# One-hot selector rows moved into spare columns of the attention mask, and the expert buffers behind them shifted by 128 bytes

### What is the reference?

```python
def expert_block(args):                       # one block of rows of one expert
    xb, e = args
    hid = xb @ w_mlp1[e] + b_mlp1[e]          # 1024 -> 2048
    glu = jnp.minimum(hid[..., ::2], SWIGLU_LIMIT)
    lin = jnp.clip(hid[..., 1::2], -SWIGLU_LIMIT, SWIGLU_LIMIT)
    act = glu * jax.nn.sigmoid(SWIGLU_ALPHA * glu) * (lin + 1.0)
    return act @ w_mlp2[e] + b_mlp2[e]        # 1024 -> 1024
...
y = y * slot_gate[:, None].astype(y.dtype)
out = jax.ops.segment_sum(y, slot_tok, num_segments=n + 1)[:n]
```

### Which lines change?

The selector `pick` no longer has a tile of its own (32 columns, 128 bytes of each partition). It is a view of columns 384 to 415 of the attention mask, in 64 partitions. It is loaded at the same point of the program, by the same transfers. Every expert buffer that lay behind it moves down by 128 bytes: the hidden rows, the activation, the gathered rows `xg`, the turned parts `xT` and `actT`, the bias parts, the sigmoid and the output rows. All of these are multiples of 512 bytes long, so they now start at 32 modulo 512 bytes, where they started at 160. The weight rings `moe.hi` and `moe.lo`, in front of them, stay where they are, at 32 modulo 512. No instruction is added or taken out.

```diff
         at = core.places["experts"] + 8 * E_PARTS * PIECE
         place = lambda name, shape, to: core.nc.alloc_sbuf_tensor_at("expert_" + name, shape, F32, offset=to)
-        self.pick, self.hid, self.act_sb = place("rows_twice", [2 * E, E], at), place("hidden", [P, 2, F], at + 4 * E), place("act", [P, F], at + 4 * E + 8 * F)
-        self.behind = at + 4 * E + 12 * F
+        self.pick = core.mask[0:2 * E, S - P:S - P + E]
+        self.hid, self.act_sb = place("hidden", [P, 2, F], at), place("act", [P, F], at + 8 * F)
+        self.behind = at + 12 * F
...
         moe.hi, moe.lo = (sb(n, [P, E_PARTS, PIECE], F32R) for n in ("weights_high", "weights_low"))
-        sb("biases_and_hidden", [P, E + 3 * F])
+        sb("biases_and_hidden", [P, 3 * F])
         assert nc.sbuf_base == moe.behind
```

### What did one profiled run look like?

One profiled execution on the slowest core, in us unless ns is written; L12 is line 12 of the kernel. 1 busy time (PEld: TensorE's weight loads), 2 busy tenths in 40 slices (PEclk: granted clock), 3 DMA queues, 4 the chain that ended last, 5 costly groups with the idle time before them and its releaser, 6 DMA issues. The chain is left out here.

```text
span 3163.6 us, 41492 instructions
## 1 busy us (share of the span) xinstructions
PE 2996.6 (95%) x13696; PEld 2360.7 (75%) x13696; DVE 2142.8 (68%) x2863; ACT 1615.3 (51%) x2080; POOL 260.5 (8%) x92
## 2 busy tenths in 40 slices
PE   6988988999999999999995999989999999989998
PEld 4655675888888888888883787778888886778887
DVE  6667656999999999999994565344444464344444
ACT  4544435777777777777772323432232324432222
POOL 0000001111122111222112000000000000000000
PEclk9978977999999999999998999999999999999999
DMA  6232237999999999999995221022232321123221
GB/s 215 93 94 80 77 115 249 360 378 373 361 376 375 375 377 375 363 372 377 376 365 209 86 67 57 18 87 93 94 100 87 100 67 50 38 77 97 94 93 67
DMA packets 202748, 609.59 MB, mean 193 GB/s; under 512 B 22280, under 2 KB 35352, under 8 KB 202560
## 3 DMA queue, kind: packets, MB, share of 16 engines
q1 hardware_dynamic: 186064, 551.03, 47.9%
q0 software_dynamic: 9808, 34.76, 2.9%
q10 hardware_dynamic: 6752, 22.15, 1.8%
HBM read 584.80 MB, written 23.07 MB: 192 GB/s over the span
## 5 line engine op out<-in xcount | busy, mean ns | idle before, releaser
L1255 DVE TENSOR_TENSOR weights_low<-pieces,weights_high 128x1024 fp32r<-128x1024 f32 x768 | 908.2, 1216 | 60.1 <-ACT weights_high L1248 56.8
L1248 ACT ACTIVATE weights_high<-pieces 128x1024 fp32r<-128x1024 f32 x768 | 796.4, 1058 | 203.2 <-PE banks L221 197.8
L219 PE MATMUL banks<-weights_high,xT_high 128*128 128x512 f32 x1024 | 409.1, 400 | 0.0
L220 PE MATMUL banks<-weights_low,xT_high 128*128 128x512 f32 x1024 | 405.6, 396 | 0.0
L221 PE MATMUL banks<-weights_high,xT_low 128*128 128x512 f32 x1024 | 405.4, 396 | 0.0
L311 ACT ACTIVATE weights_high<-weights_raw 128x1024 fp32r<-128x1024 f32 x192 | 196.0, 1050 | 297.4 <-PE banks L221 277.7
L321 DVE TENSOR_TENSOR weights_low<-weights_raw,weights_high 128x1024 fp32r<-128x1024 f32 x192 | 231.4, 1221 | 162.4 <-ACT weights_high L311 161.5
L1558 POOL DMA_INDIRECT x_rows<-h_rows,index_now x32 | 219.0, 6842 | 1382.1 <-DVE index_now L1721 1381.8
L219 PE MATMUL banks<-rowsT_high,weights_high 128*128 128x512 f32 x640 | 256.4, 401 | 7.2 <-DVE rowsT_low L2721 4.7
L220 PE MATMUL banks<-rowsT_low,weights_high 128*128 128x512 f32 x640 | 255.4, 399 | 0.0
L221 PE MATMUL banks<-rowsT_high,weights_low 128*128 128x512 f32 x640 | 255.0, 398 | 0.0
(11 more groups left out here) (409 smaller groups left out, 4882.1 us busy)
## 6 DMA issues: line engine op xcount, KB each, us to landing
pieces<-in_w_mlp SPq DMA_DIRECT2D x768, 512.0 KB, 7.7
weights_raw<-in_w_up SPq DMA_DIRECT2D x64, 512.0 KB, 3.7
weights_raw<-in_w_down SPq DMA_DIRECT2D x64, 512.0 KB, 3.2
first_raw<-in_w_ada SPq DMA_DIRECT2D x48, 512.0 KB, 3.8
weights_raw<-in_w_in SPq DMA_DIRECT2D x40, 512.0 KB, 4.2
expert_out<-y ACTq DMA_DIRECT2D x32, 512.0 KB
weights_raw<-in_w_out SPq DMA_DIRECT2D x16, 512.0 KB, 4.5
x<-in_x SPq DMA_DIRECT2D x8, 512.0 KB, 7.3
```

The lines of the kernel that those rows point to most:

```text
L219: nc.tensor.matmul(out, a[0], b[0], start=start, stop=False)
L220: nc.tensor.matmul(out, a[0], b[1], start=False, stop=False)
L1248: self.core.nc.scalar.activation(self.hi[:, c % E_PARTS, :], self.raw[:, c % E_RAW, :], ACT.Copy).then_inc(self.high.sem, 1)
L1255: self.core.nc.vector.tensor_tensor(self.lo[:, c % E_PARTS, :], self.raw[:, c % E_RAW, :], self.hi[:, c % E_PARTS, :], ALU.subtract).then_ ...
```

### How fast was the old version?

| what | before |
|---|---|
| median of 3 runs | 3169.22 us (3169.17 to 3187.89) |
| profiled execution, its own time | 3165.98 us |
| span of the profile | 3163.6 us, 41492 instructions |
| TensorE matmul busy | 2996.6 us (95%) |
| VectorE busy | 2142.8 us (68%) |
| ScalarE busy | 1615.3 us (51%) |
| mean granted TensorE clock | 0.961 |

### What happened to the run time?

Run time went down by 0.57%.

The changed kernel is slightly faster: the ratio of its time to that of before is 0.9943, with a 95% interval from 0.9923 to 0.9963. The medians of 21 runs each are 3165.88 us after and 3170.44 us before; the shortest runs are 3143.51 us and 3163.70 us. Runs of either kernel spread over some 25 to 35 us with the granted clock of TensorE (0.951 to 0.962 in the runs after), which is as much as the change is worth, so it is read from the ratio and the traces rather than from the medians.

A forecast was written before the change was run, and what follows sets the result against it. The prediction took TensorE to bound the expert stage, with what comes ahead of it early. Its terms summed to zero, so it forecast the time of before, 3168 us, with a range of 3156 to 3178 us.

The forecast's parts named there:

- TensorE bounds the expert stage: Expert stage: TensorE busy for all 300 us of both 300 us stretches at full clock, some 1350 instructions in each.
- the selector's new place is free: Expert stage: VectorE reads the selector once an expert in 209 ns, wherever it lies.
- VectorE has no price on the old place against the new one: Expert stage: VectorE takes 1217 ns on clipped hidden rows at 160 modulo 512, 1216 ns on weights' low parts at 32.
- I see no price on the old place, so I expect none to be saved: Expert stage: operations on moved buffers already take what those on unmoved ones take, so moving them saves nothing.
- The sum is zero: Whole kernel: nothing saved or added; the 8.1 us TensorE wait in 22 experts is not shortened; likeliest time as before.
- a side case: Expert-stage matmuls: moved stationary operands read worse, 3 ns on each of 4608, 14 us, giving 3183 us; other sign 3155 us.
- spread of 3 ns: Expert stage: difference between kinds of matmul, 398 and 395 ns, taken as the possible change per matmul.
- the faster side, 3155 us: Expert-stage matmuls: the same 3 ns term with the other sign; faster by over 1% had chance 0.06.
- the stated range: Whole kernel: 3156 to 3178 us; chance of staying within 1% was 0.89.
- the forecast of 3168 us: Whole kernel: predicted time, the likeliest being that of before.

### Why was the prediction wrong?

The main cause first: a matmul of the expert stage starts 227 ns after the one ahead of it when its stationary operand and its moving operand lie at the same place modulo 256 bytes, and about 232 ns when they lie 128 bytes apart. The change put them at the same place, because the 128-byte selector that used to lie between the weights and the turned rows went elsewhere. With the stationary operands alone moved, the kernel took 0.9932 of the time of before (0.9897 to 0.9967), the full effect; with everything else moved and the stationary operands left where they were, it took 1.0043 (1.0014 to 1.0071). It is the distance that counts and not the address: with the stationary operands at the address of before and the weights moved to them, the kernel took 0.9941 (0.9908 to 0.9975), and with both moved so that they stayed 128 bytes apart, 1.0007 (0.9972 to 1.0041). The 256 rests on one run: with some stationary operands 256 bytes off and the others 64 bytes off, the matmuls took 390 ns with the first, as at no distance, and 395 ns with the others.

Point by point:

- That TensorE bounds the expert stage was right. It was busy for 299.5 to 300 us of each 300 us stretch of the stage before and after, at the full clock, and the time that its matmuls gave back came out at the end: the stretch that holds the stage, with 5224 to 5226 matmuls, took 1180 us instead of 1200, and the span shrank by 20.5 us.
- That the selector's new place is free was right. The one-hot of an expert took 209 ns from its own tile and takes 209 ns from the mask.
- That VectorE has no price on the old place against the new one was right: 1217 ns before, 1218 after for the clipped hidden rows.
- The step that failed is "I see no price on the old place, so I expect none to be saved", and with it "The sum is zero". The prediction looked for a price on the place in VectorE's operations, where there is none, and took that for all engines. For the matmuls it compared kinds of product within one layout; all of these had the same distance of 128 bytes, so their 398 and 395 ns could not show what the distance costs. The difference between these two is something else and is still there after the change (393 and 390).
- The mechanism did appear in the forecast, as a side case: the stationary operands move and could be read better or worse there. Its size was taken from that unrelated spread of 3 ns, which gave 14 us, and it was left out of the sum; the time it gave for the faster side, 3155 us, lay outside the stated range. From 700 to 1500 us the steps from one of these matmuls to the next took 233.7 ns on average before and 228.4 after (232 and 227 in the median). That is 5.2 ns, or some 24 us by the 4608 matmuls of the stage; 20 us were left.
- The rest was given back at one place. In the kernel before, the first transpose of the activation starts 0.23 us after the last matmul ahead of it, and in the changed kernel 0.39 us after. That is about 0.16 us in each of 32 experts, some 5 us, an estimate from the rows of one expert of each trace, which follow; over the 31 such places in each trace the medians are 0.24 and 0.39 us. What TensorE waits for there the trace does not show.
- That the forecast of 3168 us lies near the median after, 3165.88 us, is luck. Nothing was forecast to be gained, and the ratio of 0.9943 is worth some 18 us; the medians lie only 4.56 us apart, as the runs of either kernel spread by more than the gain.

The end of an expert's last products in the timeline of TensorE before:

```profile
1046.47 0.40 PE L221 MATMUL banks<-weights_high,actT_low 128*128 128x512 f32 x1
1046.70 0.49 PE L1612 MATMUL banks<-ident,expert_act 128*128 128x128 f32 x3
```

and after:

```profile
1036.63 0.39 PE L221 MATMUL banks<-weights_high,actT_low 128*128 128x512 f32 x1
1037.02 0.54 PE L1613 MATMUL banks<-ident,expert_act 128*128 128x128 f32 x3
```

The price could have been read from the trace of the kernel before. Its first block, which is no part of the change, runs the same three products with both operands at 32 modulo 512. The groups of the kernel before from 100 to 500 us have them:

```profile
L221 PE MATMUL banks<-parts_high,first_hT_low 128*128 128x512 f32 x80 | 31.2, 389 | 0.0
L220 PE MATMUL banks<-parts_low,first_hT_high 128*128 128x512 f32 x80 | 31.2, 389 | 0.0
```

389 ns, against 395 in the expert stage for the same shape and type, on the same engine: a difference of 6 ns a matmul between two stages that differ in the layout of their operands, and the changed kernel's expert stage now shows the same 389 to 390. The starts say the same. In that stage of the kernel before

```profile
405.26 0.39 PE L219 MATMUL banks<-parts_high,first_hT_high 128*128 128x512 f32 x1
...
406.62 0.39 PE L219 MATMUL banks<-parts_high,first_hT_high 128*128 128x512 f32 x1
```

six matmuls take 1.36 us, 227 ns each.

What stays open is what happens inside. Each matmul here has a stationary operand of its own, and in the trace the load for the next one starts together with the matmul that is running, so the two reads overlap for the length of the load, 188 ns on average. The timeline of the kernel before (PEld is the load):

```profile
1000.16 0.39 PE L221 MATMUL banks<-weights_high,actT_low 128*128 128x512 f32 x1
1000.16 0.19 PEld L219 LDWEIGHTS banks<-weights_high,actT_high 128*128 128x128 f32 x1
```

That the reads get in each other's way would explain why only their distance counts, and not the address of either. The runs show the dependence on the distance; they do not show the conflict itself. The Trainium skill, on its page "TensorE: Matmul & The Clock Gate" (Part 2: What happens when you issue a matmul, step 1), says: "Loading the next tile's weights doesn't steal SBUF read bandwidth from the running matmul." The runs here do not fit a full independence of the two: moving the weights by 128 bytes with the stationary operands at their old address, or the stationary operands with the weights at theirs, made each product with a low part 5 to 6 ns shorter (394 to 395 ns before, 389 after). Here the measurement decides.

### What carries over to other kernels?

When a stage is bound by back-to-back matmuls that each load a new stationary operand, compare the distance between matmul starts, or the mean of a matmul, across stages of the same shape, type and clock; a difference of a few nanoseconds with no wait beside it is worth looking for in the layout. In this kernel it came from where the stationary and the moving operand lie relative to each other: operands of 4 bytes an element at the same place, or 256 bytes off, were 2% faster than ones with the stationary operand 64 bytes above or 128 bytes to either side, for no instruction more or less. A small tile placed between two large ones is enough to lose this, and a pad is enough to get it back: 384 bytes here.

### What was not expected of the hardware?

- The distance between matmul starts depends on the difference of two SBUF addresses: 227 ns at a difference of 0 or 256 bytes, 232 ns at 128 in either direction, 233 ns with the stationary operand 64 above, all at a granted clock of 1.00 and with 512 columns of fp32.
- The fast step was 227 ns here. The Trainium skill (page "TensorE: Matmul & The Clock Gate", the section "Wait — 56ns, not 53.3ns?") gives 215.7 ns from start to start for back-to-back matmuls of 512 columns once the array is warm. The trace of this stage does not agree: at a granted clock of 1.00, with fp32 operands and a stationary operand loaded for each matmul, no group of its three products came closer than 227 ns in the median.
- An untouched stage shows the same step. In one stage of the second block the moving rows lie at 448 and the stationary weights at 256 modulo 512, that is 192 below, or 64 above modulo 256, and in the timeline of the kernel before

```profile
2499.88 0.39 PE L219 MATMUL banks<-rowsT_high,weights_high 128*128 128x512 f32 x1
...
2501.28 0.39 PE L219 MATMUL banks<-rowsT_high,weights_high 128*128 128x512 f32 x1
```

six matmuls take 1.40 us, 233 ns each, the step that the expert stage had at a distance of 64 bytes. In another stage of that block the roles are swapped: the weights move, at 256, and the stationary rows lie at 448, or 64 below modulo 256. There

```profile
2329.85 0.39 PE L219 MATMUL banks<-weights_high,u_high 128*128 128x512 f32 x1
...
2331.22 0.39 PE L219 MATMUL banks<-weights_high,u_high 128*128 128x512 f32 x1
```

six matmuls take 1.37 us, 228 ns each, and over that stage the steps take 230 ns on average, between the fast and the slow one. So the direction of a distance of 64 bytes seems to count as well; no experiment set 64 below, and that either stage would gain from another layout was not tried.
